# Hybrid decoder step: order of scan, conv eviction and roots in the heads; SSD state decayed as a whole ahead of its sum

### What does this kernel compute?

```python
# RG-LRU, one head: conv -> two gates -> decay a -> scan
r = sigmoid(xh @ w_a + b_a);  i = sigmoid(xh @ w_x + b_x)
log_a = -8 * r * softplus(-lam);  a = exp(log_a)
mult = sqrt(-expm1(2.0 * log_a))
bt = mult * i * xf
_, h = associative_scan(_lin_combine, (a, bt), axis=1)

# SSD, in chunks of 128 tokens
seg = acum[:, :, :, None, :] - acum[:, :, None, :, :]
lmat = exp(where(causal, seg, -inf)) * dtc
def step(h, inp):                 # from chunk to chunk
    st, dec = inp
    return dec[:, :, None, None] * h + st, h
```

### Which lines change?

Four things are moved or rewritten. ScalarE evicts the conv of the own tokens ahead of the two square roots of the same job. VectorE multiplies and scans the own tokens of a head (at i = 0) ahead of the decode step of that job. The differences `seg` are one subtraction over 8 heads and one minimum, in place of eight instructions that did both for one head. The SSD state is multiplied by its decay as a whole in the "pre" step, and the "post" step only adds the new sum, ahead of the chunk's output; before, eight instructions did both, behind the output.

```diff
--- before.py
+++ after.py
@@ -1068,10 +1068,10 @@
                                 act_decay(e, w, "M", h - 1)
                             act_decay(e, w, "P", h)
                         if i == 8:
+                            act_conv(e, w, ("M", 4, h))
                             if h:
                                 act_root(e, w, "M", h - 1)
                             act_root(e, w, "P", h)
-                            act_conv(e, w, ("M", 4, h))
                         if n - DEC_N == 81:
                             act_samples_square(e, w)
                         if n - DEC_N == 83:
@@ -1180,9 +1180,11 @@
             w.wait_ge(DV, "toks")
             if n:
                 w.wait_ge(AC, "lm", (n - 1) // 9, (n - 1) % 9)
-            for h in range(8):
-                i = e.tensor_scalar(out=seg[0:q, h, 0:q], in0=Rb[0:q, h, 0:q], scalar1=tokM[0:q, c, 64 + 8 * g + h:65 + 8 * g + h], scalar2=0.0, op0=SUB, op1=ALU.min)
-            i.then_inc(*DV.ev("seg", g, c))
+            sg = seg[0:q, :, 0:q]
+            a = tokM[0:q, c, 64 + 8 * g:72 + 8 * g].unsqueeze(2).to_broadcast([q, 8, q])
+            e.tensor_tensor(out=sg, in0=Rb[0:q, :, 0:q], in1=a, op=SUB).then_inc(*DV.ev("sg", g, c))
+            w.wait_ge(DV, "sg", g, c)
+            e.tensor_scalar(out=sg, in0=sg, scalar1=0.0, scalar2=None, op0=ALU.min).then_inc(*DV.ev("seg", g, c))
 
         def dve_chunk_pre(e, w, g, c):
             c0, q = chunk_tokens(c)
@@ -1198,6 +1200,8 @@
                 wt = tokM[0:q, c, col + 8 * g:col + 8 * g + 8].unsqueeze(2).to_broadcast([q, 8, 64])
                 i = e.tensor_tensor(out=heads(out), in0=x3, in1=wt, op=MUL)
             i.then_inc(*DV.ev("xw", g, c))
+            if c < 8:
+                dve_state_decay(e, w, g, c)
             w.wait_ge(AC, "bt", g, c)
             cb = cbt[s][0:q, 0:q]
             e.tensor_tensor(out=cb, in0=cb, in1=mask if c < 8 else mask_s, op=MUL).then_inc(*DV.ev("cbt", g, c))
@@ -1209,10 +1213,20 @@
                 w.wait_ge(AC, "eo", g, c)
                 e.tensor_tensor(out=Eo[s], in0=Eo[s], in1=Cs[g % 2][:, c0:c0 + 128].unsqueeze(1).to_broadcast([128, 8, 128]), op=MUL).then_inc(*DV.ev("csc", g, c))
 
+        def dve_state_decay(e, w, g, c):
+            w.wait_ge(DC_IN, "dec")
+            w.wait_ge(AC, "hb", g, c - 1)
+            w.wait_ge(DV, "h", g, c - 1)
+            e.tensor_tensor(out=heads(hT), in0=heads(hT), in1=decM[:, 8 * g:8 * g + 8, c:c + 1].to_broadcast([128, 8, 64]), op=MUL).then_inc(*DV.ev("hd", g, c))
+
         def dve_chunk_post(e, w, g, c):
             c0, q = chunk_tokens(c)
             n = chunk_no(g, c)
             X = xs[g % 2]
+            if c < 8:
+                w.wait_ge(PE, "su", g, c)
+                w.wait_ge(DV, "hd", g, c)
+                e.tensor_tensor(out=hT, in0=hT, in1=ps_all[:, 7, :], op=ADD).then_inc(*DV.ev("h", g, c))
             w.wait_ge(PE, "y", g, c)
             if c < 8:
                 if n:
@@ -1226,14 +1240,6 @@
                 if m >= NUO:
                     w.wait_ge(UO_OUT[m % NUO], "uo", m - NUO)
                 e.tensor_tensor(out=uo[m % NUO], in0=yt, in1=zs[:, :, c0:c0 + 128], op=MUL).then_inc(*DV.ev("uo", g, c))
-                w.wait_ge(PE, "su", g, c)
-                w.wait_ge(AC, "hb", g, c - 1)
-                w.wait_ge(DV, "h", g, c - 1)
-                for h in range(8):
-                    hh = hT[:, 64 * h:64 * h + 64]
-                    w.wait_ge(DC_IN, "dec")
-                    i = e.scalar_tensor_tensor(out=hh, in0=hh, scalar=decM[:, 8 * g + h, c:c + 1], in1=ps_all[:, 7, 64 * h:64 * h + 64], op0=MUL, op1=ADD)
-                i.then_inc(*DV.ev("h", g, c))
                 return
             for cc in range(4):
                 d = cols[:, C_DSK + 4 * g + cc:C_DSK + 4 * g + cc + 1]
@@ -1384,16 +1390,16 @@
                     if n in SEG_N[p]:
                         dve_seg(e, w, p - 1, SEG_N[p].index(n))
                     if p == 4 and n >= HEAD0:
+                        h, i = (n - HEAD0) // 9, (n - HEAD0) % 9
+                        if i == 0 and h >= 2:
+                            dve_bt(e, w, "M", h - 2)
+                            dve_scan(e, w, "M", h - 2)
                         if 0 <= n - DEC_N < 80:
                             dve_decode(e, w, n - DEC_N)
                         if n - DEC_N == 80:
                             dve_samples(e, w)
                         if n - DEC_N == 84:
                             dve_samples_norm(e, w)
-                        h, i = (n - HEAD0) // 9, (n - HEAD0) % 9
-                        if i == 0 and h >= 2:
-                            dve_bt(e, w, "M", h - 2)
-                            dve_scan(e, w, "M", h - 2)
                         if i == 1 and h >= 2:
                             dve_u(e, w, h - 2)
                         if i == 2 and h:
```

### What does the profiler show before the change?

How to read it: one execution, slowest core, us unless ns; L and a number is a source line. 1 busy time by engine, 2 the same in 40 slices (tenths; PEclk the granted TensorE clock), 3 DMA queues, 4 the chain that set the end, 5 groups by cost and what they waited for, 6 DMA issues and landing times.

```text
span 2612.3 us, 40795 instructions; the slowest of 8 cores (2561.6 to 2612.3 us)
## 1 busy us (share of the span) xinstructions
PE 2412.0 (92%) x16136; PEld 1513.9 (58%) x16176; DVE 1116.4 (43%) x2243; ACT 901.9 (35%) x1285; POOL 357.1 (14%) x638
## 2 busy tenths in 40 slices
PE   5989998899998688999989999999999999999994
PEld 3556555555665455555556566666666666666662
DVE  3411563545636665666652056223212321331255
ACT  4433453454646674555563323110010011001132
POOL 1021221221211122222220000000000000000000
PEclk9998899899999889999999999999999999999997
DMA  8222425243342227877647465344444444444433
GB/s 235 68 35 47 74 53 84 52 72 70 67 79 56 62 51 162 189 173 158 159 121 171 87 135 116 66 73 73 73 68 71 73 73 73 69 70 73 73 57 137
DMA packets 160875, 241.46 MB, mean 92 GB/s; under 512 B 33808, under 2 KB 108304, under 8 KB 160688
## 3 DMA queue, kind: packets, MB, share of 16 engines
q0 software_dynamic: 38448, 131.71, 30.9%
q1 hardware_dynamic: 121088, 102.69, 14.1%
q10 hardware_dynamic: 1152, 4.46, 0.4%
HBM read 333.47 MB, written 37.05 MB: 142 GB/s over the span
## 4 chain that ended last, share of the span: by engine, by line
PE 80%; DVE 7%; ACT 5%; DMA 4%; issue 3%; SPq 1%; DVEq 0%; ACTq 0%
PE ps L564 28%; PE ps L1733 18%; PE ps L1715 18%; PE ps L1702 5%; PE ps L584 4%; DMA arena<-ac_dram 2%; PE ps L541 2%; DVE arena L1346 1%; DVE arena L1235 1%; PE ps L598 1%; DMA arena<-xp 1%; DVE arena L1184 1%; PE ps L725 1%; SPq L1568 1%; ACT arena L1001 1%
## 5 line engine op out<-in xcount | busy, mean ns | idle before, releaser
L564 PE MATMUL ps<-arena 128*128 128x364 bf16 (+4 forms) x6048 | 1023.8, 328 | 16.8 <-DVE arena L1097 6.6
L564 PEld LDWEIGHTS ps<-arena 128*128 128x128 bf16 (+1 forms) x6048 | 598.1, 101 | 373.2 <-issue 41.6
L1715 PE MATMUL ps<-arena 128*128 128x364 bf16 (+1 forms) x3072 | 475.6, 317 | 0.0
L1733 PE MATMUL ps<-arena 128*128 128x364 bf16 (+1 forms) x3072 | 475.1, 317 | 0.0
L1715 PEld LDWEIGHTS ps<-arena 128*128 128x128 bf16 x3072 | 299.9, 98 | 175.1 <-issue 0.6
L1733 PEld LDWEIGHTS ps<-arena 128*128 128x128 bf16 x3072 | 300.0, 98 | 174.5
L1764 ACT ACTIVATE arena<-ps 128x728 f32<-128x728 f32 (+1 forms) x128 | 72.8, 621 | 753.0 <-PE ps L1715 753.0
L1815 DVE TENSOR_TENSOR arena<-arena 128x1088 bf16<-128x1088 f32 x64 | 82.7, 1292 | 379.0 <-ACT arena L1764 379.0
L1437 POOL TENSOR_SCALAR arena<-arena 128x128 bf16<-128x128 bf16 x304 | 196.0, 659 | 83.4 <-PE ps L584 81.2
L1831 DVE TENSOR_TENSOR arena<-ps,arena 128x728 f32<-128x728 f32 (+1 forms) x128 | 86.7, 719 | 270.3 <-PE ps L1733 270.3
L584 PE MATMUL ps<-arena 128*128 128x364 bf16 (+3 forms) x912 | 150.2, 315 | 1.7 <-ACT arena L831 1.7
(11 more groups left out here) (202 smaller groups left out, 2061.5 us busy)
## 6 DMA issues: line engine op xcount, KB each, us to landing
arena<-w_in POOLq DMA_DIRECT2D x72, 512.0 KB, 6.5
arena<-w_up POOLq DMA_DIRECT2D x64, 512.0 KB, 5.4
arena<-w_down POOLq DMA_DIRECT2D x64, 512.0 KB, 5.4
arena<-ac_dram SPq DMA_DIRECT2D x32, 512.0 KB, 6.1
s_ssd<-arena SPq DMA_DIRECT2D x16, 1024.0 KB, 7.3
arena<-w_out POOLq DMA_DIRECT2D x32, 512.0 KB, 6.5
arena<-xm SPq DMA_DIRECT2D x12, 728.0 KB, 10.4
arena<-xr SPq DMA_DIRECT2D x16, 544.0 KB, 4.5
```

Source lines behind the costliest of these rows:

```text
L564: i = e.matmul(out, lhsT=wt[:, kc, :], rhs=xn[:, kc, c0:c0 + n], start=kc == 0, stop=kc == 15)
L1715: m = e.matmul(bks[:, ti, 0:nt], lhsT=sl[:, kc, :], rhs=hpT[:, kc, t0:t0 + nt], start=kc == 0, stop=kc == 15)
L1733: m = e.matmul(bks[:, ti, 0:nt], lhsT=sl[:, jc, :], rhs=hbuf[:, jc, t0:t0 + nt], start=jc == 0, stop=jc == 15)
```

### How long did it take before?

| | before |
|---|---|
| median of two timed runs | 2623.53 us (2606.33 and 2640.74) |
| profiled execution, time | 2613.83 us |
| profiled execution, span of the slowest core (core 6) | 2612.3 us |
| TensorE busy | 2412.0 us, 92% |
| VectorE busy | 1116.4 us, 43% |
| ScalarE busy | 901.9 us, 35% |
| granted TensorE clock, slowest core | 0.957 |
| granted clock, 800 to 900 and 900 to 1000 us | 0.88 and 0.88 |
| TensorE busy in those two stretches of 100 us | 80.08 and 79.33 us |
| granted clock, 1000 to 1100 and 1300 to 1400 us | 0.97 and 0.98 |

### Faster or slower?

Change in run time: -0.55%.

The changed kernel takes 2610.73 us in the median, the kernel before 2621.8 us, measured together. The ratio is 0.9945, with an interval from 0.9922 to 0.9969: about 14 us shorter, a third of the 41 us that were forecast. The profiled execution took 2610.14 us.

A forecast was written before the change was run, and what follows sets the result against it. TensorE, busy 92% of the span, was taken as the bound. State 20 + conv 12 + scan 7 - seg 6 = 33 us, plus 8 us of clock, took 2623.5 us to 2582 us; range 2545 to 2616 in 8 of 10 cases.

The forecast's parts named there:

- the conv's term: Gates' matmuls waiting for the conv's eviction: evicting ahead of roots and table load wins 12 of 17.0 us.
- the later roots: Square roots coming after the conv's eviction: VectorE mostly has slack for them; they eat part of the scan's gain.
- the state's term: Chunk matmuls waiting for the state update: the bank comes free some 3 us earlier, winning 20 of 29.8 us.
- The scan's term: Scan ahead of the decode step, only behind n = 62: bears on 23.4 us of gates' waits, wins 7 us.
- The seg term: Long gate waits among the chunks hang on the exponent of seg, which gains nothing: a charge of 6 us.
- The 8 us of clock: Between 800 and 1000 us: shorter stalls give back a third of 24 us lost to clock, 8 us on top.

### Why the forecast of 41 us was wrong in its size

**Main cause.** Two of the four parts of the change pull against each other. The early eviction of the conv puts itself and the load of the root's table ahead of the roots, on the path that leads over the scan to the next gate; with this one part undone the kernel took 0.9822 of the time before (0.974 to 0.9905) instead of 0.9945, and the stage of the decode steps 466.5 us instead of 490.4. What the change did win came above all from the state's update: with that part alone undone the kernel took 1.0068 of the time before (1.0023 to 1.0113).

**The step that failed: the conv's term, and in it the later roots, which were put at nothing.** The prediction said that the conv "no longer stands behind 2 us of roots and a table load", took 12 of its 17.0 us of waits, and charged nothing for the later roots, for which VectorE "mostly has slack". The waits for the conv's eviction did vanish, but the term as a whole is a loss of about 28 us: 23.9 among the decode steps and 3.7 in the stage ahead of them, where chunks and heads overlap, and 27.7 us on the cores at full clock (a mean granted clock of 0.966 or more: 2553.2 us in the changed kernel, 2525.5 us with the late eviction). Among chunks and heads every microsecond came back: conv waits 15.1 us to 0, gate waits 24.8 to 37.2 us, waits in front of the chunk's matmuls 0 to 6.4 us. With the late eviction that last wait is 0 again and the stage takes 205.9 us; with the early one kept only in that stage it takes 209.8 us. That ScalarE does the same work in another order and the gate waits for all of it is the reading of these rows. Among the decode steps only 1.8 us of conv waits were there to be won, and the order cost 23.9 us (490.4 - 466.5). There was no slack: in the changed kernel VectorE sat idle 3.21 us for the root in the turn looked at.

**That the sum came out was luck.** The four terms were forecast at 33 us together, and the cores at full clock gained 32 (2584.9 to 2553.2). But the conv's term was wrong by about 40 us (12 won against 28 lost), and the state's term was far too small. Undone one at a time the parts are worth 35 us (state), 7 (scan), 3 (seg) and -28 (conv) on those cores; that makes 17 and not 32, so they bear on one another. Without the conv's part the same change reached 0.9822.

**Why the order costs so much.** The scan started this long behind the last of the conv's matmuls: 6.25 us before, 5.93 us in the changed kernel, 4.50 us with the table loaded early (by a small square root that nobody reads, put ahead of the eviction; 0.9802 of the time before), 3.28 us with the roots first. With the roots first the table's load of 1.28 us runs while ScalarE would wait for those matmuls anyway. Evicting first exposes it. The Trainium skill, page "ScalarE: Activation LUTs", section "What ACT_TABLE_LOAD costs", gives a load about 1283 ns, and the trace agrees with 1.28 us. It adds about 1380 ns of drain to every switch of set, 2.66 us in all; here the measurement differs, as the root's first instruction started 0.02 us behind the load (1070.61 against 1069.31 + 1.28 us) and the load 0.02 us behind the eviction, so a switch took 1.3 us. The same page, section "Table sets: the hidden batching unit", states that cheap functions such as identity are in every set; the trace agrees, as the conv's eviction ran without a load of its own behind gelu and behind the root alike. So the load hangs on the root, wherever the eviction stands.

**The scan's term, 7 us, was right, and only for this combination.** With the scan put back behind the decode step the changed kernel's stage of decode steps was 5.8 us longer (496.2 against 490.4), and the cores at full clock took 7.1 us more. With the roots first the scan's place is worth about 26 us (492.5 to 466.5): 18 us of waits, the rest shorter busy time of TensorE at a higher clock. The prediction saw that the later roots eat part of the scan's gain; it did not charge what they eat to the conv's term.

**The state's term, 20 us, was too small, and right in part for another reason.** The addition and the multiplication took 0.68 and 0.70 us, as forecast, in place of 1.61 us. The rows that the term was priced on, TensorE's waits for the chunk's banks (L678 and L666), fell only from 22.6 to 15.1 us among the chunks, mean of eight cores: these matmuls wait for two banks, the second is freed by the chunk's output, and that is what the rest of the wait ends on. L698, the chunk's own matmuls, gained 8.4 us (10.7 to 2.3), where the prediction had expected a cost from the multiplication put ahead of the masks; why it gained was not tested. Together the waits fell by 15.9 us, and at a like clock the shortest core's chunks from 519.2 to 499.5 us. Undoing the update alone cost 35 us on the cores at full clock (2588.5 against 2553.2): with the new seg but the old update the chunks took 529.1 us on the shortest core, 10 us more than before the change. So the update is worth 30 us of that stage beside the new seg and about 14 us beside the old one (519.2 to 505.1).

**The seg term, a charge of 6 us, was not borne out.** With the old seg the changed kernel took 0.9939 of the time before (0.9884 to 0.9993), level with the changed one. The two new instructions take 1.22 and 0.69 us, 1.9 us together against 1.65 us. The forecast that seg gains nothing held within what the run can tell: the cores at full clock were 3.4 us slower with the old seg. The prediction hung the long gate waits of the stage of chunks and heads on seg; undoing it moved them only from 37.2 to 36.4 us.

**The 8 us of clock did not come.** Among chunks and heads the granted clock was 0.88 to 0.92 before (767 to 978 us, eight cores) and 0.86 to 0.89 in the changed kernel (761 to 970 us). The waits there had not become fewer (40.1 us before, 43.7 us in the changed kernel), so nothing came back with them. Among the decode steps it did come back where waits really went: with the eviction late again they fell by 15.9 us there and TensorE's busy time, at a higher clock, by another 8 us.

**What stays open.** The cores at full clock gained 32 us, but the slowest core only about 14. Where a trace shows a slow core in such an execution, it lost its time to a lower clock in the chunks. In the profiled execution of the changed kernel core 4 had a clock of 0.89 from 240 to 761 us, core 6 one of 0.99:

```profile
240.00:761.00 521.00, 502.81 (x3563) 313.78 (x3562) 259.40 (x518) 248.50 (x387) 114.31 (x191) 0.89 0.36 67
240.00:761.00 521.00, 497.03 (x3865) 324.95 (x3897) 289.19 (x572) 283.94 (x433) 129.40 (x210) 0.99 0.37 74
```

(core 4 and then core 6: the window, its length, the busy time of TensorE with its matmuls in brackets, and the clock as the third number from the end). Core 4 took 548.1 us for the chunks and core 6 499.5 us, 49 of the 59 us between their spans. Over the executions that the ratios count, the lowest clock of a core was 0.958 in the mean before (19 executions) and 0.952 in the changed kernel (24). By an estimate from that profiled execution, where 59 us go with 0.024 of mean clock, 0.006 are some 14 us, most of the missing 18. But these executions are not of one batch, and which cores get the lower clock changed from one execution to the next, so no run here tells whether the changed kernel provokes it. The 14 us are shown, and that the state's part and the conv's part have opposite signs is shown.

### What carries over to other kernels?

When ScalarE has a table to load, see what the load hides behind before work is put ahead of the function that needs it: here a reordering that cleared 17 us of one wait row put 24 us on another. Read a moved wait by the start of the next link of the chain (the scan, behind the end of the conv's matmuls), not by whether its own row vanished. Price the parts of a change together where they meet on one chain, and split the change by stage when the same order costs little in one and much in another.

### What did the runs show of the hardware?

A minimum against a constant over 1024 fp32 columns in SBUF took VectorE 0.69 us, a subtraction over as many columns with a tensor as second operand (8 columns, each read 128 times) 1.22 us. The prediction had priced the second pass at 0.6 to 1.2 us. Both lines of the changed kernel, timeline of core 0:

```profile
816.61 1.22 DVE L1185 TENSOR_TENSOR arena<-arena 128x1024 f32<-128x1024 f32 x1
...
817.93 0.69 DVE L1187 TENSOR_SCALAR arena<-arena 128x1024 f32<-128x1024 f32 x1
```

The Trainium skill, page "VectorE: DVE Perf Modes", section "Mode 2×_2P — use both read ports for one tensor", says that an fp32 operation on one SBUF tensor runs at twice the rate and one on two tensors does not; the two rows, 1.8 apart, agree in the main.

The granted clock differs between cores of one execution of one program. Spans and clocks of four cores of the changed kernel:

```profile
core 4: 2608.6 us, clock 0.946
core 5: 2604.4 us, clock 0.944
core 6: 2549.5 us, clock 0.970
core 7: 2551.7 us, clock 0.970
```

Cores 4 and 5 went slower together, and up to 59 us lie between the two pairs, four times what the change won on the slowest core. The difference lay in the stage of the chunks alone: there the clock was 0.90 and 0.89 on the one pair and 0.99 on the other, and behind the chunks all four had the same clock within 0.02.

Among the decode steps the busy time of TensorE for the same matmuls fell from 455 to 447 us when 15.9 us of its waits went, at a granted clock of 0.98 to 0.99 in place of 0.97 to 0.98. There a microsecond of waits that went was worth about 1.5 us.
